# Keys, values, scores and units computed on raw transposed tokens, with the adaLN scale blocks loaded ahead of the key and value weights

**Trace summary.** One profiled execution on the slowest core, in us unless ns is written; L12 is line 12 of the kernel. 1 busy time (PEld: TensorE's weight loads), 2 busy tenths in 40 slices (PEclk: granted clock), 3 DMA queues, 4 the chain that ended last, 5 costly groups with the idle time before them and its releaser, 6 DMA issues.

```text
span 483.5 us, 5106 instructions; the slowest of 8 cores (471.5 to 483.5 us)
## 1 busy us (share of the span) xinstructions
PE 439.4 (91%) x1972; PEld 336.0 (69%) x1972; DVE 249.1 (52%) x271; ACT 277.8 (57%) x380; POOL 184.7 (38%) x106
## 2 busy tenths in 40 slices
PE   1959799889999999999869999999899999998776
PEld 0101377768788888888658989987788888786555
DVE  0233566563344434225976646357583144678685
ACT  2794495672434343235769977929936553667650
POOL 0002510041674647000643877517977591410000
PEclk9989579999999999999979999999999999999999
DMA  7899558661433331178966654577365576799921
GB/s 204 254 268 350 206 152 305 239 238 44 159 115 115 115 115 65 45 267 265 270 263 204 231 174 148 201 172 260 134 200 192 156 279 260 236 317 343 363 89 45
DMA packets 22644, 97.39 MB, mean 201 GB/s; under 512 B 2646, under 2 KB 6616, under 8 KB 13658
## 3 DMA queue, kind: packets, MB, share of 16 engines
q1 hardware_dynamic: 21600, 96.42, 59.0%
q10 hardware_dynamic: 1020, 0.64, 0.7%
HBM read 88.67 MB, written 8.39 MB: 201 GB/s over the span
## 4 chain that ended last, share of the span: by engine, by line
PE 65%; DMA 14%; DVE 7%; ACT 4%; POOL 4%; issue 4%; SPq 1%; POOLq 0%; ACTq 0%; DVEq 0%
PE ps L1341 46%; PE ps L1609 9%; DMA w_raw<-stream_dram 6%; DMA ada<-ada_dram 5%; PE ps L1353 4%; DVE w_lo L982 4%; PE ps L1384 3%; ACT w_hi L631 3%; DMA hn_raw<-h_rows 2%; PE ps L1375 2%; POOL w_lo L556 1%; POOL xh L562 1%; POOL hn_lo L618 1%; DVE ada_rows L1039 1%; POOL yaT_lo L621 1%
## 5 line engine op out<-in xcount | busy, mean ns | idle before, releaser
L631 ACT CAST w_hi<-w_raw 128x2048 fp32r<-128x2048 f32 x62 | 117.5, 1912 | 36.4 <-DMA w_raw<-stream_dram 36.3
L982 DVE TENSOR_TENSOR w_lo<-w_raw,w_hi 128x2048 fp32r<-128x2048 f32 x44 | 108.0, 2477 | 28.9 <-ACT w_hi L631 28.8
L556 POOL TENSOR_TENSOR w_lo<-w_raw,w_hi 128x2048 fp32r<-128x2048 f32 x18 | 88.0, 4894 | 88.9 <-ACT w_hi L631 88.9
L1341 PE MATMUL ps<-w_hi,own_hi 128*128 128x512 f32 x120 | 49.9, 416 | 2.2 <-POOL w_lo L556 1.2
L1341 PE MATMUL ps<-w_lo,own_hi 128*128 128x512 f32 x120 | 48.3, 403 | 0.0
L1341 PE MATMUL ps<-w_hi,own_lo 128*128 128x512 f32 x120 | 48.2, 401 | 0.0
L1384 PE MATMUL ps<-ada,vec_cols 128*2 128x512 f32 x64 | 30.8, 644 | 15.0 <-DMA ada<-ada_dram 15.0
L618 POOL TENSOR_TENSOR hn_lo<-hn_raw,hn_hi 128x512 fp32r<-128x512 f32 x20 | 33.9, 1714 | 25.7 <-ACT hn_hi L912 25.7
L562 POOL TENSOR_TENSOR xh<-xh,mod_rows 128x1024 f32<-128x1024 f32 x9 | 21.5, 2390 | 48.2 <-DVE xh L1022 33.4
L1384 PEld LDWEIGHTS ps<-ada,vec_cols 128*2 128x2 f32 x64 | 5.5, 89 | 39.3 <-issue 37.6
L1609 PE MATMUL ps<-p_hi,hn_hi 128*128 128x512 f32 x80 | 31.3, 392 | 1.0 <-DVE yaT_raw L1202 0.6
(11 more groups left out here) (217 smaller groups left out, 937.9 us busy)
## 6 DMA issues: line engine op xcount, KB each, us to landing
w_raw<-stream_dram SPq DMA_DIRECT2D x62, 1024.0 KB, 7.3
ada<-ada_dram SPq DMA_DIRECT2D x8, 1024.0 KB, 22.5
xh<-tokens_dram SPq DMA_DIRECT2D x10, 512.0 KB, 4.4
h_rows<-xh SPq DMA_DIRECT2D x10, 512.0 KB, 2.6
hn_raw<-h_rows SPq DMA_DIRECT2D x20, 256.0 KB, 3.7
kv_rows<-kvst SPq DMA_DIRECT2D x10, 256.0 KB, 2.1
k_raw<-kv_rows SPq DMA_DIRECT2D x1, 1280.0 KB, 7.5
v_raw<-kv_rows SPq DMA_DIRECT2D x1, 1280.0 KB, 11.7
```

Source lines behind the costliest of these rows:

```text
L556: pool.tensor_tensor(w[SLOT[n]][1][:], w_raw(n), w[SLOT[n]][0][:].bitcast(F32), ALU.subtract).then_inc(w_lo_pool, 1)
L631: act.copy(w[SLOT[n]][0][:], w_raw(n)).then_inc(w_hi, 1)
L982: dve.tensor_tensor(w[SLOT[n]][1][:], w_raw(n), w[SLOT[n]][0][:].bitcast(F32), ALU.subtract).then_inc(w_lo_dve, 1)
L1341: ins = pe.matmul(out, stat[a], mov[b], start=start and k == 0 and i == 0, stop=stop and k == len(terms) - 1 and i == 2)
```

**Timings so far.**

| what | value |
|---|---|
| time, median of 3 runs | 484.92 us (483.02 to 485.1) |
| profiled execution: its own time | 485.33 us |
| span of its slowest core (all 8: 471.5 to 483.5) | 483.5 us |
| busy PE, PEld | 439.4 us (91%), 336.0 us (69%) |
| busy DVE, ACT, POOL | 249.1, 277.8, 184.7 us (52%, 57%, 38%) |
| HBM read, written | 88.67 MB, 8.39 MB |

**Reference program.**

```python
def rms_norm(x, w=None):
    y = xf * lax.rsqrt(jnp.mean(xf * xf, axis=-1, keepdims=True) + NORM_EPS)
    ...
def adaln_params(cvec, w_ada, b_ada):
    mod = jax.nn.silu(cvec) @ w_ada + b_ada
    return split_cols(mod, (D_MODEL, D_MODEL, D_MODEL))
...
def trunk_layer(x, ctx, c, c_ctx, norm_w, w_ada, b_ada, w_in, ...):
    shift, scale, gate = adaln_params(c, w_ada, b_ada)
    shift_c, scale_c, gate_c = adaln_params(c_ctx, w_ada, b_ada)
    hx = rms_norm(x, norm_w) * (1 + scale[:, None]) + shift[:, None]
    hc = rms_norm(ctx, norm_w) * (1 + scale_c) + shift_c
    px = hx @ w_in
    ret_k, ret_v, att_k, att_v, ret_q, ret_g, att_q, att_g, mg_ret, mg_att = split_cols(px, IN_SPLITS)
    pc = hc @ w_in[:, :KV_COLS]
    ...
    y_ret = retention_branch(ret_q, kx, vx, ret_g, log_gamma, ctx_states)
    ...  # q and k: per-head rms_norm, rotary positions on latent tokens
    y_att = gqa_block_attention(qxa, k_all, v_all) * jax.nn.silu(att_g)
    out = merge_branches(y_ret, y_att, mg_ret, mg_att, w_o_ret, w_o_att, w_out)
    x_new = x + gate[:, None] * out
```

**Change tried.** The loop over the tiles works on tokens that are transposed as they are, without norm and shift. On the transposed tile the adaLN scale (with the norm weight) is a factor of each partition, so it comes as a column (`col`), applied by VectorE as the tile leaves PSUM. The root-mean-square factor of a token is applied behind the product (`fix_kv` for keys and values, `masked` for scores), and the shift gets a tile of its own, `"b"`, which goes once through `kv` and once through `scores` and is added to the others. Only the own tile and the context tiles are normalised ahead of the product. The order is now: all of `kv` (11 units, the own tile late), then the retention queries, `qp`, then all of `scores` (11 units). The units read raw tokens from the input and only context rows from DRAM; what is missing is put on in PSUM (`ctx_op`, `raw_op`), for which a matmul with ones sums the scores. Keys and values stay in SBUF. The adaLN product runs in four column groups of 32 columns, its bias is brought in by a matmul (`inj`), and the blocks are loaded in the order scale (2, 3), key and value weights, shift (0, 1).

```diff
...
 def stream_order():
-    order = []
-    for ch in range(2):
-        order += [("rq", ch, kh) for kh in range(2)]
-    order += [("kv", 0, kh) for kh in range(2)]
+    order = [("kv", 0, kh) for kh in range(2)]
+    order += [("rq", ch, kh) for ch in range(2) for kh in range(2)]
...
+SLOTS = 8
+KV_SLOTS = (7, 0)
...
+KV_SEQ = [1, 2, 3, 4, 5, 6, 7, "b", 0, 8, 9]
+NI = len(KV_SEQ)
+I_SHIFT, I_OWN = KV_SEQ.index("b"), KV_SEQ.index(0)
+X_SEQ = [t for t in KV_SEQ if t != "b"]
+J_OF = {t: j for j, t in enumerate(X_SEQ)}
+I_OF = {t: i for i, t in enumerate(KV_SEQ)}
+SC_SEQ = [1, "b"] + [t for t in range(2, T)]
+UNIT_OF = {t: o for o, t in enumerate([0] + SC_SEQ)}
+NU = len(UNIT_OF)
+ADA_SEQ = (2, 3, 0, 1)
+COLS = 32
...
-            load_ada(0)
-            load_ada(1)
             load_x(0)
+            load_x(1)
             load_ada(2)
             load_ada(3)
-            load_w(0)
-            load_w(1)
-            for n in range(3):
-                sp.wait_ge(ada_used, n + 1)
-                load_w(2 + n)
-            load_x(1)
+            load_w(N_KV)
+            load_w(N_KV + 1)
+            load_x(2)
+            load_x(3)
+            load_ada(0)
+            load_x(4)
+            sp.wait_ge(ada_used, ADA_SEQ.index(3) + 1)
+            load_ada(1)
+            load_x(5)
+            load_x(6)
+            load_w(N_RQ)
+            load_x(7)
+            load_w(N_RQ + 1)
+            load_x(8)
+            load_x(9)
+            load_w(N_RQ + 2)
...
+            for i, t in enumerate((8, 9)):
+                sp.wait_ge(c_ready, i + 1)
+                sp.dma_start(c_rows[i], xh[J_OF[t] % 3][:]).then_inc(c_spilled[i], 16)
+            for i, t in enumerate((8, 9)):
+                sp.wait_ge(h_raw, raw_no(I_OF[t]))
+                sp.dma_start(cT_rows[i], raw_of[t]).then_inc(cT_spilled, 16)
+            for n in range(N_RQ + 3, N_AQ + 4):
...
-            sp.dma_start(k_raw[:], kv_rows[:, :, 0:ATT_KV_W].rearrange("t p n -> p t n")).then_inc(k_in, 16)
...
+                rows = tokens[t] if t < XT else c_rows[t - XT]
+                sp.dma_start(hn[m % HN][2][:], rows[:, dh * W:(dh + 1) * W]).then_inc(hn_in[m % HN], 16)
...
+            for half in range(2):
+                for i in range(2):
+                    high_x(i, half)
+            hi_kvw(N_KV)
+            mask_ctx(0)
+            hi_kvw(N_KV + 1)
+            for i in range(1, NI - 1):
+                if i >= 2:
+                    kv_rows_out(i - 1)
+                high_x(i + 1)
+                if i == 1:
+                    kv_rows_out(0)
+                    squares(2)
+                    squares(3)
+                    mask_ctx(1)
+                elif i < 5:
+                    mask_x(2 * i - 3)
+                    mask_x(2 * i - 2)
+                    if i == 2:
+                        squares(4)
+                    if i == 4:
+                        squares(5)
...
+            def raw_x(i, half=None):
+                t = KV_SEQ[i]
+                dve.wait_ge(x_turned, turns(i))
+                dve.wait_ge(cols_out, 1 if half == 0 else 2)
+                ks = slice(0, KT) if half is None else slice(4 * half, 4 * half + 4)
+                dst, src = raw_of[t][:, ks, :], turned_x(i)[:, ks, :]
+                if t == 0:
+                    dve.wait_ge(cols_out, 4)
+                    step.then(dve.tensor_tensor(dst, src, spread_col(0, ks), ALU.mult))
+                    ins = dve.tensor_tensor(dst, dst, spread_col(1, ks), ALU.add)
+                elif t < XT:
+                    ins = dve.tensor_tensor(dst, src, spread_col(0, ks), ALU.mult)
+                else:
+                    dve.wait_ge(c_spilled[t - XT], 16)
+                    ins = dve.tensor_copy(dst, src)
+                ins.then_inc(h_raw, 1)
...
+            def fix_kv(t):
+                dve.wait_ge(kv_out, max(I_OF[t], I_SHIFT) + 1)
+                for v, at in ((k_raw, 0), (v_raw, ATT_KV_W)):
+                    ins = dve.scalar_tensor_tensor(out=v[:, t, :], in0=v[:, t, :], scalar=r_col(t), in1=bkv[:, at:at + ATT_KV_W],
+                                                   op0=ALU.mult, op1=ALU.add)
+                ins.then_inc(fixed, 1)
...
+            def masked(t):
+                o = UNIT_OF[t]
+                dve.wait_ge(sc_done, o + 1)
+                v, src = p_raw[:, pos_of(t), :], ps[:, 4 + o % 4, :]
                 if 0 < t < XT:
-                    dve.wait_ge(k_ready, t)
-                elif t == 0:
+                    dve.wait_ge(bq_out, 1)
+                    dve.wait_ge(p_done, t)
+                    step.then(dve.scalar_tensor_tensor(out=p_part[:], in0=src, scalar=r_col(t), in1=bq[:], op0=ALU.mult, op1=ALU.add))
+                    src = p_part[:]
+                dve.tensor_tensor(v, v, src, ALU.mult).then_inc(p_done, 1)
...
+            def ctx_op(dh):
+                dve.wait_ge(op_unit, T * dh + CT)
+                for b in range(4):
+                    k = 4 * dh + b
+                    dve.scalar_tensor_tensor(out=opT_raw[:, k, :], in0=sum_bc[:], scalar=col[:, 1, k:k + 1], in1=ps[:, 4 + b, :],
+                                             op0=ALU.mult, op1=ALU.add).then_inc(op_ctx, 1)
+            def raw_op(dh):
+                dve.wait_ge(op_unit, T * (dh + 1))
+                dve.wait_ge(op_ctx, 4 * (dh + 1))
+                for b in range(4):
+                    k = 4 * dh + b
+                    dve.scalar_tensor_tensor(out=opT_raw[:, k, :], in0=ps[:, 4 + b, :], scalar=col[:, 0, k:k + 1], in1=opT_raw[:, k, :],
+                                             op0=ALU.mult, op1=ALU.add).then_inc(op_raw, 1)
...
-            for n in range(4):
-                if n >= 2:
-                    pe.wait_ge(rows_sum, n - 1)
...
+            def ada_rows(m):
+                n = ADA_SEQ[m]
+                bank = 6 + m % 2
+                if m == 0:
+                    pe.wait_ge(zeroed, 3)
+                    pe.wait_ge(brow_in, 16)
+                    pe.wait_ge(c_wide_done, 1)
+                if m >= 2:
+                    pe.wait_ge(cols_out, m - 1)
+                rows = 2 if n >= 2 else 1
+                pe.matmul(ps[0:COLS, bank, :], inj[0:rows, :], brow[0:rows, n * W:(n + 1) * W], start=True, stop=False)
                 for k in range(KT):
                     if k % 4 == 0:
                         pe.wait_ge(ada_in[2 * n + k // 4], 16)
-                    ins = pe.matmul(ps[0:2, n % 2, :], vecs[:, k, :], ada_block(n)[:, k, :], start=k == 0, stop=k == KT - 1)
+                    g = k % 4
+                    ins = pe.matmul(ps[COLS * g:COLS * (g + 1), bank, :], c_wide[:, k, :], ada_block(n)[:, k, :],
+                                    start=k < 4 and g > 0, stop=k >= 4)
                 ins.then_inc(ada_used, 1)
-            pe.wait_ge(rows_in, 64)
-            spread_rows(0, 4)
-            def turn_h(t):
-                h_rows_ready(pe, t)
-                if t == 1:
-                    pe.wait_ge(bc_out, 8)
-                if t == 2:
-                    pe.wait_ge(qp_lo, RH)
-                if t >= 2:
-                    pe.wait_ge(ht_lo, t - 1)
-                turn([span(2 * (t % 2), 2)[:, k * P:(k + 1) * P] for k in range(KT)],
-                     [xh[t % 2][:, k * P:(k + 1) * P] for k in range(KT)]).then_inc(h_turned, 1)
-            def kv(t, part=range(KT)):
-                if t == 0:
-                    wait_lo(pe, N_KV)
-                    wait_lo(pe, N_KV + 1)
-                    pe.wait_ge(rq_out, 2)
-                pe.wait_ge(ht_lo, t + 1)
-                if t >= 2:
-                    pe.wait_ge(kv_out, t - 1)
-                    pe.wait_ge(k_squared, t - 1)
-                ins = passes(ps[:, 4 + t % 2, :], [(both(hT(t), lambda v: v[:, k, :]), piece(N_KV + k // 4, k % 4))
-                                                   for k in part], start=part[0] == 0, stop=part[-1] == KT - 1)
-                if part[-1] == KT - 1:
+            def ada_cols(m):
+                n = ADA_SEQ[m]
+                if m == 0:
+                    pe.wait_ge(pick_in_s, 16)
+                pe.wait_ge(ada_summed, m + 1)
+                for q in range(4):
+                    ins = pe.matmul(ps[:, 6 + m % 2, 2 * q:2 * q + 2], sums[:, n, q * P:(q + 1) * P], pick[:, :, 0],
+                                    start=True, stop=True)
+                ins.then_inc(cols_done, 1)
...
+            def kv(i, ks=range(KT), first=True, last=True):
+                if first and i >= 2:
+                    pe.wait_ge(kv_out, i - 1)
+                terms = []
+                for k in ks:
+                    terms.append((both(hT(i), lambda v: v[:, k, :]), piece(N_KV + k // 4, k % 4)))
+                ins = passes(ps[:, 4 + i % 2, :], terms, start=first, stop=last)
+                if last:
                     ins.then_inc(kv_done, 1)
-            def scores(t):
-                if t == 0:
-                    pe.wait_ge(qp_lo, RH)
-                pe.wait_ge(ht_lo, t + 1)
```

(196 more changed lines are left out.)

810 lines of the change are left out of this document (436 added, 374 removed).

**After the run.** Run time went up by 4.9%.

The changed kernel took 508.77 us, the kernel before on the same chip 483.97 us (medians; profiled execution 509.1 us). The ratio is 1.0486, with a 95% interval of 1.0397 to 1.0576: slower by about 24 us, where 479 us was forecast. All eight cores are slower, by 20.7 us on average at the last matmul.

A forecast was written before the change was run, and what follows sets the result against it. Up to the attention queries the kernel was taken as bound first by loading, then by TensorE. The terms 29 - 11 - 7 - 3 + 3 - 5 gave about 6 us gained: 479 us, range 468 to 490.

The forecast's parts named there:

- the estimate of 5 us for new waits: TensorE up to the attention queries: 5 us lost, as queries and keys lose filler units, the last query piece loads late.
- the stages behind the scores: Stages behind the attention queries: they keep their TensorE work, and the saved spills weren't on the path; no time was set.
- the earlier start: First key and value matmuls: 6.3 MB in at about 27 us, loop starting near 31 us, 29 us sooner.
- the shift's two units: TensorE's loop, behind the earlier start: the two units of the shift add 11 us.
- its two adaLN blocks: TensorE: the two shift blocks of adaLN add 4 to 15 us by how far column groups overlap, taken as 7.
- the spread: TensorE's loop: spreading the context rows, the ones and the columns adds 3 us.
- what falls away: TensorE's loop: the former spread and one transposition are no longer needed, 3 us gained.

**Why the prediction was wrong.**

**The main cause: a sum handed over by GpSimd, at the head of the attention queries.** The redesign needs the sum of all latent tiles' scores, so that the shift can be put on behind the units. GpSimd adds it up between eight rotations of the keys, and TensorE multiplies it with ones before it takes the attention queries, although nothing needs the product for more than 100 us: on the slowest core the matmul starts at 229.1 us and VectorE's first use of the sum at 357.0. TensorE stood still there for 7.9 to 8.3 us on each of the eight cores. With that matmul alone moved behind the queries the kernel took 493.5 us instead of 508.8 (483.97 before the change): 15 of the 24 us. In the mean of the cores 8.2 us of this came back at the wait and 3.9 us in the attention stage, where the lists of the engines met otherwise. Whether it would have done as well to put GpSimd's last addition ahead of its last two rotations, no run shows.

**The step that failed is the estimate of 5 us for new waits.** It put a price on the waits of the retention queries, the last query piece and the context tiles, and none on the sum of the scores; for the stages behind the scores it said that they keep their TensorE work, which was true and missed the point: their start had got a new condition. On the slowest core TensorE waited 19.1 us between its first product and the attention queries (11.2 in the loop, 7.9 for the sum), before 4.8: 14.3 us more, not 5. The second step is the earlier start, forecast 29 us and measured 22.7 on that core. Of the 23 us between the forecast and the measured start of the attention queries there (6 us sooner forecast, 17 later measured), the waits make up 9.3, the start 6.3, the other added work 1, and the runs do not fully place the remaining 6.5 us: 2.3 of them are the slow products behind the wait for the sum, 1.7 those behind a wait in the loop.

The wait costs more than its 7.9 us. Windows of core 7 in the changed kernel (us, PE, PEld, DVE, ACT, POOL, granted clock, DMA share, GB/s):

```profile
192.00:221.00 29.00, 28.89 (x120) 23.62 (x120) 26.20 (x31) 11.28 (x9) 28.44 (x31) 0.94 0.14 46
221.00:229.00 8.00, 0.20 (x1) 0.00 (x0) 0.69 (x1) 0.36 (x1) 7.67 (x15) 0.68 0.03 8
229.00:238.00 9.00, 8.90 (x27) 6.45 (x28) 0.00 (x0) 0.59 (x1) 4.53 (x2) 0.72 0.16 43
```

Behind the wait the granted clock is 0.72 over nine us, part of them at 1.2 instead of 2.4 GHz: the ones and the first 24 products take 8.8 us (229.1 to 237.9), where 5.5 + 1.0 would do. The starts are 0.43 us apart up to 234.0 us and 0.23 us from there on. The wait (7.9), the slow stretch (2.3) and the matmul (1.0) make 11.2 us on this core, nearly all of the 11.6 us that the mean core loses between the scores and the first key transposition.

**Why GpSimd is late.** Its rotation of a key tile takes 2.7 us alone and up to 8.6 us beside VectorE, which scales keys and splits weights in the same stretch. With the rotations left out (the keys stay unrotated) TensorE did not wait for the sum at all, its wait of 2.0 us at 190 us went too, and the core that had needed 507.2 us needed 487.1. So the list as a whole is what comes late; how much of that is the rotations' own work and how much their stretching beside VectorE, no run takes apart. The Trainium skill, "SBUF — State Buffer", section "Who interferes with whom", says that a VectorE operation with both inputs in SBUF contends with GpSimd's reads and that such a lock is exclusive. The clearest case here agrees: a split that takes 2.28 us alone began 0.05 us behind one of GpSimd that took 4.59, and ended 6.7 us later.

**The earlier start was overrated.** The forecast set the first product 29 us sooner, from the bytes that had to land: in at 27 us, so a start near 31. Measured: 22.7 us on that core (60.3 to 37.6), 20.5 in the mean. The slowest core, on which the forecast rested, was also the one that had started latest before, by 3.7 us against the mean. The other 5 us lie between those bytes and the product. On core 7, the slowest, two things ended right ahead of it. One is a chain over TensorE, VectorE and ScalarE (scale product, sum, column, tile, split) with the first weight piece split only behind it; VectorE's part of that split, in two halves, of which the first is done near 37.4 us:

```profile
36.25 2.36 DVE L1145 TENSOR_TENSOR w_lo<-w_raw,w_hi 128x1024 fp32r<-128x1024 f32 x2 [0.25 <-ACT w_hi L743]
```

The other is the transposition of the third token tile, which stands ahead of the first product in TensorE's list; the forecast counted two tiles. That tile's load ended only at 36.0 us:

```profile
35.98 1.97 PE L1594 MATMUL ps<-ident,xh 128*128 128x128 f32 x8 [2.96 <-DMA xh<-tokens_dram]
```

With the weight piece split earlier and the product ahead of that transposition, on top of the ones moved and the values split early, the products started at 32.6 us in the mean instead of 36.9. This was worth under 1 us in the end (494.4 and 497.4 us instead of 495.4 and 496.6).

**What the loop costs was about right.** From the first product to the end of the scores the mean core takes 180.3 us, before 156.0: 24.3 more, where 23 were forecast. On core 7, which takes 28.2 us more, the terms are: the shift's two units 11 (forecast 11), its two adaLN blocks 7.3 with the columns (7), the spread 2.6 (3 with the ones, which take 1.0 and come behind the scores), what falls away 3 (3), waits 11.2 instead of 4.8, so 6.4 more (5). Some 4 us remain, of which 1.7 can be placed. Behind the wait of 2.0 us at 190 us the first 12 matmuls took 4.4 us, where 12 of the same width take 2.7, with a granted clock of 0.66 from 192 to 197 us and 1.00 after it:

```profile
192.11 0.50 PE L1582 MATMUL ps<-qp_hi,hx_hi 128*128 128x512 f32 x1 [2.01 <-DVE hx_lo L1307]
...
196.55 0.40 PE L1582 MATMUL ps<-qp_hi,hx_hi 128*128 128x512 f32 x1
```

With a start 20.5 us sooner and 24.3 us more to do, the redesign loses 3.8 us in the mean by the end of the scores, where 6 were forecast to be won.

**The attention stage was taken as unchanged.** It lost 4.1 us in the mean, with the same work: VectorE's and GpSimd's splits now fell together, and on core 7 TensorE waited 1.0 and 2.8 us for them. With the attention values alone split early the stage was 5.6 us shorter and the kernel took 503.0 us instead of 508.8. Moving only the ones also took away the wait of 2.8 us and left one of 1.7, and both moves together gained no more than the ones alone, so these collisions are a matter of when the lists of the two engines meet, and not of a cost of their own.

**What stays.** With both moves (the ones behind the queries, the values split early) the kernel is still 1.9% slower than before (ratio 1.0191, 1.0142 to 1.0241). Of those 9 us, about 5 are there at the end of the scores (217.4 instead of 212.6 in the mean) and 2 more by the second key transposition; the last 3 lie behind it, where TensorE waits for splits, but no run takes them apart. So the direction of the forecast would have been wrong without the wait for the sum too.

**What to carry to other kernels.**

A redesign that moves work off the front gives the stages behind it new conditions; list each new wait of the bounding engine, with the place of what it waits for in its producer's list, and put a product that is needed late behind the work that is needed now. Price an engine's list beside its neighbour, not alone: here the same rotation took 2.7 or 8.6 us. A lead in the start counts only less what was added behind it, and it should be read from the mean of the cores, not from the one that happened to start last.

**What the runs showed of the hardware.**

- Matmuls in four column groups of 32 overlapped for the greater part: the 16 records of one adaLN block took 1.92 us, 0.12 us each, at the full clock. Before, one column group at a time, 28 records took 12 us at a granted clock of 1.00, 0.43 us each.
- The load of the third token tile (512 KB) was issued at 23.1 us, and TensorE could transpose it only at 36.0 us, behind 2 MB of weights and among 2 MB of a shift block; before, such a tile took 4.4 us in the median from issue to landing. That the other loads held it up is likely, but no run isolates it.
- A wait of TensorE of 2.0 us was followed by a granted clock of 0.66 over 5 us and 1.00 after it, and cost 1.7 us besides its own length; one of 7.9 us was followed by 0.72 over 9 us and cost 2.3 us besides.
